# LRU gate products of a four-layer decoder step: from one fp32 matmul each to three fp32r matmuls, moved behind the block's last chunk

## The chip, the cores and the metric

The kernel runs on one core of one Trainium2 chip. The metric is the device time of one launch in microseconds (us). Below, PE is TensorE, ACT is ScalarE, DVE is VectorE, POOL is GpSimd, and SP is the engine that issues most of the DMAs.

## The reference, cut to what matters

One inference step of a decoder with four layers, for a prompt of 1024 tokens and 8 single-token samples (together T = 1032 columns), all in fp32. The layers are retention, differential attention, RG-LRU, and retention again. The change touches the RG-LRU layer (layer 2), which computes

```
xb, g  = split(h @ w_in, 2)                         # 1024 -> 2 x 1536
xconv  = conv_b + sum(xc[:, k:k+T] * conv_w[k] for k in range(4))
r      = sigmoid(einsum('btnc,ncd->btnd', xconv by 12 blocks of 128, wa) + ba)
i      = sigmoid(einsum('btnc,ncd->btnd', xconv by 12 blocks of 128, wx) + bx)
log_a  = -8 * r * softplus(-lambda);   a = exp(log_a)
b      = sqrt(-expm1(2 * log_a)) * (i * xconv)
hs     = scan: hs[t] = a[t] * hs[t-1] + b[t]
out    = (hs * silu(g)) @ w_out
```

The two einsums with wa and wx are the gate products: for each of 12 blocks two 128 x 128 matrices, applied to 128 channels x 1032 columns.

## The kernel before, in words

Activations lie transposed: 128 channels on the partitions, 1032 tokens along the free dimension, cut into three chunks of 384, 384 and 264 columns. A "unit" is one 128-column slice of a weight matrix. Each large product is made of three fp32r matmuls per 128-row tile of the contraction: high weight by high activation, high by low, low by high. For that, ACT copies a unit's weights into Wh (split_hi, line 232, two halves) and POOL subtracts to get Wl (split_lo, line 241, two halves). PE then runs unit_chunk (lines 285 to 287): 8 tiles x 3 = 24 matmuls for one chunk of one unit. The output goes to one of two PSUM banks in turn, bank (j + c) % 2 for unit j and chunk c, so a chunk can begin only when the chunk before the last one has been read out (semaphore unit_ev).

The RG-LRU layer runs 12 blocks. In block n PE goes through six chunks, s = 0 to 5: s = 0, 1, 2 are the block's x unit (j = 0), s = 3, 4, 5 are its g unit (j = 1). Behind s = 4 PE runs the six gate products of the block (line 1860), each one fp32 matmul of 384 or 264 columns with the conv's output xcv as moving operand, into banks 2 to 7. The profile shows each of them as two MATMUL records. They wait for the conv (l_xc).

Every engine works through its own list in program order. What each does for block n:

- ACT (lru_act): split_hi of the g unit; copies chunks 0 to 2 of the x unit to xpad (line 1893); split_hi of the next block's x unit; tanh of g chunks 0 and 1 (g_tanh, line 1882); then gates_act: six tanh of the gate products (line 1910), exp (1914), tanh (1915), g_tanh(2), and a sqrt (1919) that waits for DVE.
- DVE (lru_dve): copies the parameters (1962); waits for xpad; three small copies (1967 to 1969); the conv, four taps (1974 to 1979); g_mul(0) and g_mul(1) (line 1989), which read the g chunks out of PSUM and so free the banks; then states: gm (2004), 2005, 2006, g_mul(2), 2011 to 2013, the scan (2014), and three copies (2017 to 2019).
- POOL (lru_pool): split_lo of block n's g unit, split_lo of the next x unit, then product(n) (line 2041), which waits for the scan. So product(n - 1) stands ahead of split_lo of block n's g unit, which PE needs for s = 3.
- SP (lru_sp): stores the product to DRAM (1801), loads the gate weights two blocks ahead (1805), and the two next weight units (224).

In the last block the states part is taken out of the block and runs inside the output stage (tail), and DVE and ACT go on with the first tiles of the output stage.

Of the kernel before, what the change touches and what calls it, by code (L numbers as in the profile page):

```python
# [15 lines left out]
P = 128  # L16
# [129 lines left out]
def trunk(nc, A, LAYERS=4):  # L146
    ctx = ExitStack()
    with ctx:
        def sb(name, shape, dt=F32):
            return ctx.enter_context(nc.sbuf_tensor(name, shape, dt))  # L150

        def sem(name):
            return ctx.enter_context(nc.semaphore(name))
# [14 lines left out]
        eps_t = sb("eps_t", [P, 1])  # L168
        ptab = sb("ptab", [1, NS * PAGES], I32)
        ASZ = 22984  # L170
        arena_t = sb("arena", [P, ASZ])
        psum = ctx.enter_context(nc.psum_tensor("psum", [P, 8, 512], F32))
        bank = [psum[:, i, :] for i in range(8)]
        on_d = nc.dram_tensor("scratch_on", (2 * KT, P, T), F32, kind="Internal").ap()
# [6 lines left out]

        def arena():
            return Arena(arena_t[:, :], ASZ)


        w_loaded = sems("w_loaded", 2)
# [410 lines left out]
        def prior(n):  # L597
            return n + 1

        def done(n):  # L600
            return n + 2
# [1177 lines left out]
        wax = al.take(2, 2, P)  # L1779
        sp_ = [al.take(LRU_B) for _ in range(6)]  # L1780
        tmp_s = al.take(NS)

        l_ld, l_set, l_z = sem("l_ld"), sem("l_set"), sem("l_z")
        l_xc = sem("l_xc")
        l_gt, l_tg = sem("l_gt"), sem("l_tg")

        l_at, l_m, l_sq, l_h = sem("l_at"), sem("l_m"), sem("l_sq"), sem("l_h")
# [1 line left out]
        l_wl = sems("l_wl", 2)  # L1789
        l_pr, l_hst, l_ost = sem("l_pr"), sem("l_hst"), sem("l_ost")  # L1790
        l_oev = sem("l_oev")
        CREDITS += [(x, 1) for x in (l_xc, l_tg, l_at, l_m, l_sq, l_h, l_th, l_pr)] + [(l_gt, 12)]
        CREDITS += [(x, 16) for x in (l_hst,)]
        LU, LF = UNIT_AT[2], FILL_AT[2]

# [48 lines left out]
            sp.wait_ge(l_ost, 16)  # L1844

        def lru_pe(pe):
            def block(n, slot, pair, first=False):
                unit, n1, n2, n3, n6 = lru_at(n)
                for s in range(6):
                    if not (first and s < NC_):  # L1850
                        unit_chunk(pe, unit, s // NC_, s % NC_, LF)
                    if s == 4:
                        pe.wait_ge(l_set, 1)
                        pe.wait_ge(l_xc, done(n1.at(0)))
                        pe.wait_ge(l_wl[slot], pair * 32 + 32)
                        pe.wait_ge(l_tg, prior(n6.at(0)))
                        for c in range(NC_):
                            c0, w = CHUNKS[c]
                            for x in range(2):
                                nc.tensor.matmul(bank[2 + 3 * x + c][:, 0:w], wax[:, slot, x, :], xcv[:, c0:c0 + w],  # L1860
                                                 start=True, stop=True).then_inc(l_gt, 1)

            block(0, 0, 0, True)
            block(1, 1, 0)
            for i in range(1, LRU_B // 2):
                block(i * 2, 0, i)
                block(i * 2 + 1, 1, i)
            out_pe(pe, 2, LU + LRU_IN, [(6, 0), (7, KT)], LAST == 2)

        def lru_setup_act(act):  # L1870
# [3 lines left out]
        def lru_act(act):  # L1874
            def block(n, first=False, last=False):
                unit, n1, n2, n3, n6 = lru_at(n)

                def g_tanh(c):
                    c0, w = CHUNKS[c]
                    act.wait_ge(unit_ps, ps_val(unit.at(1), c))  # L1880
                    act.wait_ge(l_pr, prior(n1.at(0)))
                    act.activation(lg[:, c0:c0 + w], unit_bank(1, c)[:, 0:w], ACT.Tanh, scale=0.5).then_inc(l_th, 1)

                if not first:
                    split_hi(act, unit, unit, 1)
                act.wait_ge(l_xc, prior(n1.at(0)))
                for c in range(NC_):
                    c0, w = CHUNKS[c]
                    act.wait_ge(unit_ps, ps_val(unit.at(0), c))
                    wp = min(w, SEQ - c0)  # L1890
                    if wp < w:
                        act.activation(xs8, unit_bank(0, c)[:, wp:w], ACT.Copy)
                    act.activation(xpad[:, 3 + c0:3 + c0 + wp], unit_bank(0, c)[:, 0:wp], ACT.Copy).then_inc(unit_ev, 1)
                split_hi(act, unit, unit, 2)
                g_tanh(0)
                g_tanh(1)
                if last:
                    g_tanh(2)
                    fill_high(act, FILL_AT[2] + 1, 0)
                    return  # L1900
                gates_act(n, g_tanh)
                act.wait_ge(unit_ev, ev_val(unit.at(1), 2))

            def gates_act(n, g_tanh=None):
                unit, n1, n2, n3, n6 = lru_at(n)
                for c in range(NC_):
                    c0, w = CHUNKS[c]
                    for x in range(2):
                        act.wait_ge(l_gt, n6.at(2 * c + x) + 13)
                        act.activation((gtr, gti)[x][:, c0:c0 + w], bank[2 + 3 * x + c][:, 0:w], ACT.Tanh, scale=0.5,  # L1910
                                       bias=lp[:, LBA + x:LBA + x + 1]).then_inc(l_tg, 1)
                act.wait_ge(l_tg, done(n6.at(5)))
                act.wait_ge(l_h, prior(n1.at(0)))
                act.activation(ga, gtr, ACT.Exp, scale=lp[:, LNY:LNY + 1], bias=lp[:, LNY:LNY + 1])
                act.activation(gtr, gtr, ACT.Tanh, scale=lp[:, LY:LY + 1], bias=lp[:, LY:LY + 1]).then_inc(l_at, 1)
                if g_tanh is not None:
                    g_tanh(2)
                act.wait_ge(l_m, done(n1.at(0)))
                act.activation(gm, gm, ACT.Sqrt, scale=0.25).then_inc(l_sq, 1)

            block(0, True)
            for n in range(1, LRU_B - 1):
                block(n)
            block(LRU_B - 1, last=True)

            def tail(act):
                gates_act(LRU_B - 1)

            def states(act):
                act.wait_ge(l_oev, 1)  # L1930
                act.dma_start(A["lru_cols"], lout.rearrange("p n c -> p (n c)")).then_inc(l_ost, 16)

            out_act(act, 2, LU + LRU_IN, LU + LRU_IN, [(6, 0), (7, KT)], LAST == 2, beside={5: tail, 8: states}, begun=True)
# [23 lines left out]
        def lru_dve(dve, ch):  # L1957
            ch.link(nc.vector.memset(xpad[:, 0:3], 0.0))

            def block(n, last=False):  # L1960
# [29 lines left out]
                                                   unit_bank(1, c)[:, 0:w], ALU.add, ALU.mult).then_inc(unit_ev, 1)  # L1990

                g_mul(0)
                g_mul(1)
                if last:
                    stage_dve(dve, stage_of(2), FILL_AT[2] + 1, 0, 0.5, 0)
                    g_mul(2)
                    stage_dve(dve, stage_of(2), FILL_AT[2] + 1, 0, 0.5, 1)
                    return
                states(n, g_mul)

            def states(n, g_mul=None):
                unit, n1, n2, n3, n6 = lru_at(n)
                dve.wait_ge(l_at, done(n1.at(0)))
                ch.link(nc.vector.tensor_tensor(gm, ga, ga, ALU.mult))
                nc.vector.scalar_tensor_tensor(gm, gm, 1.0, gtr, ALU.add, ALU.mult).then_inc(l_m, 1)
                ch.link(nc.vector.scalar_tensor_tensor(gti, gti, 1.0, xcv, ALU.add, ALU.mult))
                if g_mul is not None:
                    g_mul(2)
                dve.wait_ge(l_sq, done(n1.at(0)))
                dve.wait_ge(l_pr, prior(n1.at(0)))  # L2010
                nc.vector.tensor_tensor(tmp_s, ga[:, SEQ:T], lp[:, LH0:LH0 + NS], ALU.mult)
                ch.link(nc.vector.tensor_tensor(gti, gti, gm, ALU.mult))
                nc.vector.tensor_tensor(hb[:, SEQ:T], tmp_s, gti[:, SEQ:T], ALU.add)
                nc.vector.tensor_tensor_scan(hb[:, 0:SEQ], ga[:, 0:SEQ], gti[:, 0:SEQ], 0.0, ALU.mult, ALU.add)\
                  .then_inc(l_h, 1)
                dve.wait_ge(l_h, done(n1.at(0)))
                nc.vector.tensor_copy(lo[:, OHS:OHS + NS], hb[:, SEQ:T])
                ch.link(nc.vector.tensor_copy(lo[:, OH:OH + 1], hb[:, SEQ - 1:SEQ]))
                ch.link(nc.vector.tensor_copy(lout[:, bass.ds(n, 1), :].rearrange("p a c -> p (a c)"), lo))
# [10 lines left out]
            out_dve(dve, ch, 2, LU + LRU_IN, [(6, 0), (7, KT)], LAST == 2, 0.5, beside={5: tail}, begun=True)  # L2030

        def lru_pool(pool):
            def block(n, js):
                for j in js:
                    split_lo(pool, Pos(LU, n, 2), j + 1)
                product(n)

            def product(n):
                pool.wait_ge(l_h, done(n))
                pool.wait_ge(l_hst, n * 16 + 16)  # L2040
                pool.tensor_tensor(pb, hb, lg, ALU.mult).then_inc(l_pr, 1)

            block(0, (1,))
            for n in range(1, LRU_B - 1):
                block(n, (0, 1))
            for j in range(2):
                split_lo(pool, Pos(LU, LRU_B - 1, 2), j + 1)
            out_pool(pool, 2, LU + LRU_IN, [(6, 0), (7, KT)], LAST == 2, beside={3: lambda: product(LRU_B - 1)})


# [117 lines left out]
```

## Time and profile before

| | us |
|---|---|
| median of 3 runs | 3280.51 (3278.51 to 3281.19) |
| the profiled execution, its own time | 3279.73 |
| its span | 3277.9 |
| PE busy | 3150.1 (96%) |
| DVE busy | 1359.8 (41%) |
| ACT busy | 1197.6 (37%) |
| POOL busy | 560.3 (17%) |
| mean granted TensorE clock | 0.983 of full |

All times in rows are us from the start of the span. "Busy" of an engine is the time in which it has an instruction running; on PE, matmuls are pipelined, so that the time of one record is longer than the distance from one start to the next. The RG-LRU blocks lie between 1837 and 2160 us.

### The profile page before, as it was taken

To read this page: it belongs to the slowest core of one execution; us is meant where nothing else is said; L and a number is where in the kernel's file an instruction comes from. 1 tells how busy PE (TensorE), PEld (TensorE's weight loads), DVE (VectorE), ACT (ScalarE), POOL (GpSimd) and SP (SyncE) were. 2 spreads that over 40 slices of the span, in tenths; PEclk is the share of its full clock that TensorE was granted. 3 is DMA by queue.
4 is the path that set the end of the run, shared out by engine and by line. 5 is a ranking of instruction groups with operands and counts; after the bars stand their busy time and mean duration, and the time that the engine had idled before them with its cause. 6 is when DMAs were issued, how large, how long until landed. Compare 5 with 4: busy or idle time off the path is not lost.

```text
span 3277.9 us, 50860 instructions
## 1 busy us (share of the span) xinstructions
PE 3150.1 (96%) x19786; PEld 2806.0 (86%) x19786; DVE 1359.8 (41%) x3416; ACT 1197.6 (37%) x2501; POOL 560.3 (17%) x432
## 2 busy tenths in 40 slices
PE   6999999999998999999979899989899999999999
PEld 5979798887997888888859899979797979898799
DVE  3241513226344444444445677753524151322631
ACT  3232323223234555554543555532323232322421
POOL 1112021110211111011101222322111211111021
PEclk8999999999999999999989999989999999999999
DMA  5848586676323444444453122232144242424632
GB/s 168 251 151 248 167 241 195 205 247 202 128 60 115 142 139 149 149 142 142 149 185 93 34 63 64 63 108 60 44 128 125 86 149 89 145 83 157 218 126 81
DMA packets 529297, 450.24 MB, mean 137 GB/s; under 512 B 24802, under 2 KB 464098, under 8 KB 529058
## 3 DMA queue, kind: packets, MB, share of 16 engines
q1 hardware_dynamic: 422978, 325.24, 32.0%
q10 hardware_dynamic: 106080, 121.74, 10.9%
q8 instruction: 159, 2.61, 0.3%
q14 instruction: 80, 0.66, 0.1%
HBM read 348.05 MB, written 165.97 MB: 157 GB/s over the span
## 4 chain that ended last, share of the span: by engine, by line
PE 85%; DVE 7%; ACT 3%; issue 2%; DMA 2%; SPq 0%; POOL 0%; ACTq 0%; DVEq 0%
PE psum L285 21%; PE psum L286 21%; PE psum L287 21%; PE psum L918 3%; PE psum L914 3%; PE psum L1321 2%; PE psum L1348 2%; DVE Hl L325 2%; PE psum L910 2%; DVE hraw L369 2%; PE psum L893 1%; PE psum L1337 1%; DVE hraw L419 1%; PE psum L1860 1%; PE psum L1391 1%
## 5 line engine op out<-in xcount | busy, mean ns | idle before, releaser
L285 PE MATMUL psum<-Hh,Wh 128*128 128x384 f32 (+1 forms) x4896 | 1634.7, 334 | 84.7 <-DVE Hl L325 27.3
L286 PE MATMUL psum<-Hl,Wh 128*128 128x384 f32 (+1 forms) x4896 | 1575.8, 322 | 0.0
L287 PE MATMUL psum<-Hh,Wl 128*128 128x384 f32 (+1 forms) x4896 | 1575.2, 322 | 0.0
L285 PEld LDWEIGHTS psum<-Hh,Wh 128*128 128x128 f32 x4896 | 931.9, 190 | 137.5 <-issue 50.6
L241 POOL TENSOR_TENSOR Wl<-wraw,Wh 128x512 fp32r<-128x512 f32 (+1 forms) x416 | 531.7, 1299 | 2521.0 <-ACT Wh L232 2519.9
L286 PEld LDWEIGHTS psum<-Hl,Wh 128*128 128x128 f32 x4896 | 933.0, 191 | 6.2 <-issue 0.3
L287 PEld LDWEIGHTS psum<-Hh,Wl 128*128 128x128 f32 x4896 | 930.7, 190 | 0.0
L232 ACT ACTIVATE Wh<-wraw 128x512 fp32r<-128x512 f32 (+1 forms) x416 | 235.3, 616 | 266.6 <-PE psum L287 150.4
L427 DVE TENSOR_TENSOR xT<-psum,xT 128x384 f32<-128x384 f32 x168 | 86.3, 514 | 293.2 <-PE psum L287 292.5
L318 ACT ACTIVATE Hh<-hraw 128x384 fp32r<-128x384 f32 (+1 forms) x252 | 116.5, 489 | 145.3 <-DVE hraw L419 74.2
L973 ACT ACTIVATE hraw<-psum 128x384 f32<-128x384 f32 (+1 forms) x96 | 44.0, 458 | 315.3 <-PE psum L287 315.3
L1095 DVE SCALAR_TENSOR_TENSOR arena<-arena 128x512 f32<-128x512 f32 x128 | 102.3, 850 | 110.3 <-ACT arena L1008 110.3
L1059 DVE COPY arena<-psum 128x384 f32<-128x384 f32 (+1 forms) x96 | 48.6, 506 | 211.9 <-PE psum L893 211.9
L1589 ACT ACTIVATE arena<-arena 128x256 f32<-128x256 f32 (+7 forms) x128 | 98.2, 769 | 86.5 <-DVE arena L1654 86.3
L325 DVE TENSOR_TENSOR Hl<-hraw,Hh 128x384 fp32r<-128x384 f32 (+1 forms) x252 | 119.4, 509 | 14.4 <-ACT Hh L318 13.9
L918 PE MATMUL psum<-arena 128*128 128x512 f32 x256 | 120.3, 592 | 0.0
L979 ACT ACTIVATE arena<-psum 128x384 f32<-128x384 f32 (+1 forms) x96 | 44.0, 458 | 208.8 <-PE psum L287 208.8
L1054 DVE TENSOR_SCALAR arena<-psum,arena 128x384 f32<-128x384 f32 (+1 forms) x48 | 27.5, 574 | 211.3 <-PE psum L893 211.3
L575 DVE TENSOR_SCALAR arena<-arena 128x1 f32<-128x1 f32 x72 | 11.1, 154 | 250.2 <-ACT hraw L1003 250.2
L1650 DVE CUSTOM_DVE_ANT_0 arena<-psum,arena 128x256 f32<-128x256 f32 (+7 forms) x128 | 91.9, 754 | 50.0 <-PE psum L1321 48.5
L914 PE MATMUL psum<-arena 128*128 128x512 f32 x224 | 105.3, 592 | 0.0
L918 PEld LDWEIGHTS psum<-arena 128*128 128x128 f32 x256 | 48.6, 190 | 61.2 <-issue 61.2
(200 smaller groups left out, 2864.9 us busy)
## 6 DMA issues: line engine op xcount, KB each, us to landing
wraw<-in_ret_w_in SPq DMA_DIRECT2D x96, 512.0 KB, 4.3
scratch_kc<-in_cache_kt SPq DMA_DIRECT2D x64, 512.0 KB, 6.4
scratch_vc<-in_cache_vt SPq DMA_DIRECT2D x64, 512.0 KB, 6.8
arena<-in_state_ret ACTq DMA_DIRECT2D x64, 512.0 KB, 7.0
out_ret_state_sample<-arena ACTq DMA_DIRECT2D x64, 512.0 KB, 5.1
arena<-scratch_kc SPq DMA_DIRECT2D x64, 512.0 KB, 4.3
arena<-scratch_vc SPq DMA_DIRECT2D x64, 512.0 KB, 4.4
scratch_on<-arena ACTq DMA_DIRECT2D x78, 256.0 KB, 2.4
```

Source lines behind the costliest of these rows:

```text
L232: act.activation(Wh[:, j % 2, x], wraw[:, j % 2, x], ACT.Copy).then_inc(w_hi, 1)
L241: pool.tensor_tensor(Wl[:, j % 2, x], wraw[:, j % 2, x], Wh[:, j % 2, x].bitcast(F32), ALU.subtract)\
L285: nc.tensor.matmul(out, hi, xh, start=(k == 0), stop=False)
L286: nc.tensor.matmul(out, hi, xl, start=False, stop=False)
L287: last = nc.tensor.matmul(out, lo, xh, start=False, stop=(k == kt - 1))
L318: act.activation(Hh[:, k, c0:c0 + w], hraw[:, n % HR, 0:w], ACT.Copy).then_inc(h_hi, 1)
L325: nc.vector.tensor_tensor(Hl[:, k, c0:c0 + w], hraw[:, n % HR, 0:w], Hh[:, k, c0:c0 + w].bitcast(F32), ALU.subtract).then_inc(h_lo, 1)
L914: last = nc.tensor.matmul(OB[:, :], qdT[:, r % 2, x, :], St[:, x, :], start=False, stop=(x == 1))
L918: last = nc.tensor.matmul(sbk[:, :], ktok[:, r, x * P:(x + 1) * P], vtok[:, r, :], start=True, stop=True)
L1095: last = nc.vector.scalar_tensor_tensor(sring[:, b % 4, x, :], vbr[:, b % 4, :], kT[:, x, SEQ + b:SEQ + b + 1], sring[:, b % 4, x, :], ALU ...
L1589: act.activation(x, x, ACT.Exp, bias=nm2[:, s % 2, m:m + 1], accum_out=(l8[:, s:s + 1], l1[:, s % 2:s % 2 + 1])[m]).then_inc(d_ex, 1)
L1650: nc.vector.tensor_tensor_reduce(out=(S0[t % 3], S1[t % 2])[m][:, 0:W], in0=SSC[m][:, 0:W], in1=strip[:, SEQ - W:SEQ], scale=1.0, scalar=- ...
```

## The change

- Two fp32r copies of xcv (xch, xcl) and of the block's two gate matrices (wxh, wxl) are placed in the arena of SBUF.
- ACT makes wxh (128 x 256) behind split_hi of the g unit, and xch (128 x 1032) behind g_tanh(0) once the conv is done. DVE makes xcl (128 x 1032) behind g_mul(0), once xch is done. POOL makes wxl (128 x 256) between the two split_lo of a block.
- PE runs the gate products behind s = 5, no longer behind s = 4, each as three fp32r matmuls (18 in all) in place of one fp32 matmul.
- g_tanh(2) on ACT now stands ahead of the six gate tanh, and g_mul(2) on DVE ahead of states.
- ACT's wait at a block's end for the last unit_ev is gone.

```diff
-                    if s == 4:
+                    if s == 5:
                         pe.wait_ge(l_set, 1)
-                        pe.wait_ge(l_xc, done(n1.at(0)))
-                        pe.wait_ge(l_wl[slot], pair * 32 + 32)
+                        pe.wait_ge(l_wlo, done(n1.at(0)))
+                        pe.wait_ge(l_xl, done(n1.at(0)))
                         pe.wait_ge(l_tg, prior(n6.at(0)))
...
-                                nc.tensor.matmul(bank[2 + 3 * x + c][:, 0:w], wax[:, slot, x, :], xcv[:, c0:c0 + w],
-                                                 start=True, stop=True).then_inc(l_gt, 1)
+                                out = bank[2 + 3 * x + c][:, 0:w]
+                                nc.tensor.matmul(out, wxh[:, x, :], xch[:, c0:c0 + w], start=True, stop=False)
+                                nc.tensor.matmul(out, wxh[:, x, :], xcl[:, c0:c0 + w], start=False, stop=False)
+                                nc.tensor.matmul(out, wxl[:, x, :], xch[:, c0:c0 + w], start=False, stop=True)\
+                                    .then_inc(l_gt, 1)
...
                 if not first:
                     split_hi(act, unit, unit, 1)
+                act.wait_ge(l_wl[n % 2], n // 2 * 32 + 32)
+                act.activation(wxh, wax[:, n % 2, :, :], ACT.Copy).then_inc(l_wh, 1)
...
                 g_tanh(0)
+                act.wait_ge(l_xc, done(n1.at(0)))
+                act.activation(xch, xcv, ACT.Copy).then_inc(l_xh, 1)
                 g_tanh(1)
+                g_tanh(2)
                 if last:
-                    g_tanh(2)
                     fill_high(act, FILL_AT[2] + 1, 0)
                     return
-                gates_act(n, g_tanh)
-                act.wait_ge(unit_ev, ev_val(unit.at(1), 2))
+                gates_act(n)
...
                 g_mul(0)
+                dve.wait_ge(l_xh, done(n1.at(0)))
+                nc.vector.tensor_tensor(xcl, xcv, xch.bitcast(F32), ALU.subtract).then_inc(l_xl, 1)
                 g_mul(1)
...
-                states(n, g_mul)
+                g_mul(2)
+                states(n)
...
+            def gate_lo(n):
+                pool.wait_ge(l_wh, done(n))
+                pool.tensor_tensor(wxl, wax[:, n % 2, :, :], wxh.bitcast(F32), ALU.subtract).then_inc(l_wlo, 1)
+
             def block(n, js):
                 for j in js:
                     split_lo(pool, Pos(LU, n, 2), j + 1)
+                    if j == js[0]:
+                        gate_lo(n)
                 product(n)
```

## Rows read from the trace of the kernel before

**Rows 1.** The page: busy time, share of span and instructions of PE.
```profile
PE 3150.1 (96%) x19786; PEld 2806.0 (86%) x19786; DVE 1359.8 (41%) x3416; ACT 1197.6 (37%) x2501; POOL 560.3 (17%) x432
```
**Rows 2.** Busy time by stretch, one block: length, PE, PEld, DVE, ACT, POOL, clock, DMA.
```profile
1986.10:2013.30 27.20, 26.78 (x156) 24.85 (x156) 20.44 (x27) 14.14 (x23) 7.45 (x5) 1.00 0.22 63
```
**Rows 3.** PE's timeline, 1962 to 1990: start, length, engine, line, count, [idle before].
```profile
1962.41 0.48 PE L285 MATMUL psum<-Hh,Wh 128*128 128x264 f32 x1
1965.51 0.34 PE L285 MATMUL psum<-Hh,Wh 128*128 128x384 f32 x1
1969.54 0.34 PE L287 MATMUL psum<-Hh,Wl 128*128 128x384 f32 x1
1970.01 0.41 PE L285 MATMUL psum<-Hh,Wh 128*128 128x384 f32 x1
1977.33 0.41 PE L285 MATMUL psum<-Hh,Wh 128*128 128x384 f32 x1
1986.25 3.71 PE L1860 MATMUL psum<-arena 128*128 128x384 f32 x12 [0.28 <-issue]
1989.61 0.48 PE L285 MATMUL psum<-Hh,Wh 128*128 128x264 f32 x1
```
**Rows 4.** DVE's timeline, 1965 to 1988.
```profile
1965.75 1.24 DVE L2004 TENSOR_TENSOR arena<-arena 128x1032 f32<-128x1032 f32 x1 [5.35 <-ACT arena L1915]
1969.44 0.43 DVE L1989 SCALAR_TENSOR_TENSOR arena<-arena,psum 128x264 f32<-128x264 f32 x1
1971.21 2.28 DVE L2014 TENSOR_TENSOR_SCAN arena<-arena 128x1024 f32<-128x1024 f32 x1
1976.05 1.22 DVE L1962 COPY arena<-arena 128x41 f32<-128x41 f32 x1
1986.08 1.21 DVE L1989 SCALAR_TENSOR_TENSOR arena<-arena,psum 128x384 f32<-128x384 f32 x2
```
**Rows 5.** DVE's timeline one block earlier.
```profile
1944.50 2.28 DVE L2014 TENSOR_TENSOR_SCAN arena<-arena 128x1024 f32<-128x1024 f32 x1
1958.20 0.54 DVE L1989 SCALAR_TENSOR_TENSOR arena<-arena,psum 128x384 f32<-128x384 f32 x1
```
**Rows 6.** POOL's timeline: the split_lo of a g unit.
```profile
1975.94 2.52 POOL L241 TENSOR_TENSOR Wl<-wraw,Wh 128x512 fp32r<-128x512 f32 x2
```
**Rows 7.** ACT's timeline, 1959 to 1988.
```profile
1959.97 3.32 ACT L1910 ACTIVATE arena<-psum,arena 128x384 f32<-128x384 f32 x6 [0.15 <-PE psum L1860]
1969.90 1.16 ACT L232 ACTIVATE Wh<-wraw 128x512 fp32r<-128x512 f32 x2 [0.54 <-PE psum L287]
1987.18 1.23 ACT L1910 ACTIVATE arena<-psum,arena 128x384 f32<-128x384 f32 x2 [0.67 <-PE psum L1860]
```
**Rows 8.** PE's timeline: the first matmul behind four of its gaps.
```profile
989.86 0.45 PE L285 MATMUL psum<-Hh,Wh 128*128 128x384 f32 x1 [1.78 <-POOL Wl L241]
2154.86 0.56 PE L285 MATMUL psum<-Hh,Wh 128*128 128x264 f32 x1 [4.34 <-DVE arena L1989]
2162.05 0.41 PE L285 MATMUL psum<-Hh,Wh 128*128 128x384 f32 x1 [1.57 <-DVE Hl L325]
3089.18 0.66 PE L285 MATMUL psum<-Hh,Wh 128*128 128x384 f32 x1 [2.65 <-DVE Hl L325]
```
**Rows 9.** Stretches behind three of them, as in rows 2; the clock is third from the end.
```profile
989.80:993.20 3.40, 3.34 (x19) 3.34 (x20) 2.85 (x3) 1.73 (x5) 3.22 (x4) 1.00 0.02 0
2154.80:2160.40 5.60, 5.54 (x24) 5.34 (x24) 1.36 (x4) 0.00 (x0) 0.00 (x0) 0.50 0.31 94
3089.10:3092.50 3.40, 3.32 (x10) 3.17 (x11) 3.40 (x8) 1.66 (x5) 0.00 (x0) 0.51 0.80 251
```
**Rows 10.** DVE's timeline: block 0's g_mul(0) and scan, block 10's scan.
```profile
1851.62 0.55 DVE L1989 SCALAR_TENSOR_TENSOR arena<-arena,psum 128x384 f32<-128x384 f32 x1
1863.95 2.28 DVE L2014 TENSOR_TENSOR_SCAN arena<-arena 128x1024 f32<-128x1024 f32 x1
2132.25 2.28 DVE L2014 TENSOR_TENSOR_SCAN arena<-arena 128x1024 f32<-128x1024 f32 x1
```

More of the change, by code:

```diff
@@ L170, in trunk @@
         ASZ = 22984
+        arena_at = (nc.sbuf_base + 31) // 32 * 32
         arena_t = sb("arena", [P, ASZ])
+        assert nc.sbuf_base == arena_at + 4 * ASZ
         psum = ctx.enter_context(nc.psum_tensor("psum", [P, 8, 512], F32))
@@ L183, in arena, with take_r @@
             return Arena(arena_t[:, :], ASZ)
+        def take_r(name, base, al, *shape):
+            n, at = int(np.prod(shape)), base + 4 * al.at
+            assert at % 32 == 0
+            al.take(n)
+            v = nc.alloc_sbuf_tensor_at(name, [P, n], F32R, offset=at, align_bytes=32)[:, :]
+            if len(shape) == 1:
+                return v
+            kw = {"abcd"[i]: shape[i] for i in range(1, len(shape))}
+            names = " ".join("abcd"[:len(shape)])
+            return v.rearrange(f"p ({names}) -> p {names}", **kw)
         w_loaded = sems("w_loaded", 2)
@@ L1781, in trunk @@
         tmp_s = al.take(NS)
+        al.at = (al.at + 7) // 8 * 8
+        xch, xcl = take_r("xch", arena_at, al, T), take_r("xcl", arena_at, al, T)
+        wxh, wxl = take_r("wxh", arena_at, al, 2, P), take_r("wxl", arena_at, al, 2, P)
         l_ld, l_set, l_z = sem("l_ld"), sem("l_set"), sem("l_z")
-        l_xc = sem("l_xc")
+        l_xc, l_xh, l_xl = sem("l_xc"), sem("l_xh"), sem("l_xl")
+        l_wh, l_wlo = sem("l_wh"), sem("l_wlo")
         l_gt, l_tg = sem("l_gt"), sem("l_tg")
@@ L1791, in trunk @@
         l_oev = sem("l_oev")
-        CREDITS += [(x, 1) for x in (l_xc, l_tg, l_at, l_m, l_sq, l_h, l_th, l_pr)] + [(l_gt, 12)]
+        CREDITS += [(x, 1) for x in (l_xc, l_xh, l_xl, l_wh, l_wlo, l_tg, l_at, l_m, l_sq, l_h, l_th, l_pr)] + [(l_gt, 12)]
         CREDITS += [(x, 16) for x in (l_hst,)]
@@ L1846, in lru_pe, with block @@
         def lru_pe(pe):
-            def block(n, slot, pair, first=False):
+            def block(n, first=False):
                 unit, n1, n2, n3, n6 = lru_at(n)
@@ L1859, in block @@
                             for x in range(2):
-                                nc.tensor.matmul(bank[2 + 3 * x + c][:, 0:w], wax[:, slot, x, :], xcv[:, c0:c0 + w],
-                                                 start=True, stop=True).then_inc(l_gt, 1)
[L1863 to L1867, printed above, removed]
+                                out = bank[2 + 3 * x + c][:, 0:w]
[3 more added lines that the diff above has]
+                                    .then_inc(l_gt, 1)
+            block(0, True)
+            for n in range(1, LRU_B):
+                block(n)
             out_pe(pe, 2, LU + LRU_IN, [(6, 0), (7, KT)], LAST == 2)
@@ L1895, in block, with gates_act @@
                 g_tanh(0)
+                act.wait_ge(l_xc, done(n1.at(0)))
+                act.activation(xch, xcv, ACT.Copy).then_inc(l_xh, 1)
                 g_tanh(1)
+                g_tanh(2)
                 if last:
-                    g_tanh(2)
                     fill_high(act, FILL_AT[2] + 1, 0)
                     return
-                gates_act(n, g_tanh)
-                act.wait_ge(unit_ev, ev_val(unit.at(1), 2))
-            def gates_act(n, g_tanh=None):
+                gates_act(n)
+            def gates_act(n):
                 unit, n1, n2, n3, n6 = lru_at(n)
@@ L1915, in gates_act @@
                 act.activation(gtr, gtr, ACT.Tanh, scale=lp[:, LY:LY + 1], bias=lp[:, LY:LY + 1]).then_inc(l_at, 1)
-                if g_tanh is not None:
-                    g_tanh(2)
                 act.wait_ge(l_m, done(n1.at(0)))
@@ L1998, in block, with states @@
                     return
-                states(n, g_mul)
-            def states(n, g_mul=None):
+                g_mul(2)
+                states(n)
+            def states(n):
                 unit, n1, n2, n3, n6 = lru_at(n)
@@ L2006, in states @@
                 ch.link(nc.vector.scalar_tensor_tensor(gti, gti, 1.0, xcv, ALU.add, ALU.mult))
-                if g_mul is not None:
-                    g_mul(2)
                 dve.wait_ge(l_sq, done(n1.at(0)))
@@ L2047, in lru_pool @@
                 split_lo(pool, Pos(LU, LRU_B - 1, 2), j + 1)
+                if j == 0:
+                    gate_lo(LRU_B - 1)
             out_pool(pool, 2, LU + LRU_IN, [(6, 0), (7, KT)], LAST == 2, beside={3: lambda: product(LRU_B - 1)})
```

## The prediction

> **What bounds the kernel now.** The page first: PE is busy for 96% of the span [rows 1], and a stretch of one LRU block says the same, 26.78 of 27.20 us [rows 2]. That would make PE's own work the only thing to price. The timelines of one block, laid side by side, say more. PE has two small gaps per block: s = 0 starts at 1965.51, its last matmul at 1969.54, 0.175 us behind each other, so it could end at 1969.71, but s = 1 starts at 1970.01; and the gate products start 0.28 us late at 1986.25 [rows 3]. The first gap is g_mul(2), which DVE ran at 1969.44 [rows 4]. The second is the conv, behind which DVE took g_mul(0) at 1986.08 [rows 4].
>
> These short gaps are the visible end of a ring over three engines, and the reader should follow it once round, from the end of one scan to the end of the next (1971.21 + 2.28 = 1973.49 [rows 4]): DVE's copies and conv up to g_mul(0) at 1986.08, 12.59 us; gate products 0.17 later at 1986.25 [rows 3]; first gate tanh at 1987.18, 0.93 later [rows 7]; from first gate tanh to L2004 1965.75 - 1959.97 = 5.78 us [rows 4, 7]; from L2004 to the scan's end 1973.49 - 1965.75 = 7.74 us [rows 4]. Sum 27.21 us: the 27.2 us of that block [rows 2]. One block earlier the scan ended at 1946.78 and g_mul(0) started at 1958.20 [rows 5], 11.42 us, and the ring had 26.0 us, less than PE's own work (26.6, below). Ten blocks took 2134.53 - 1866.23 = 268.3 us between scan ends [rows 10], 26.83 each. So the ring is as long as PE's work already, and whatever is put into it counts in full.
>
> **What the change does to PE's work.** The six fp32 products, twelve records, take from 1986.25 to 1989.61, 3.36 us; s = 5, 24 matmuls of 264 columns, from 1962.41 to 1965.51, 3.10 us, 0.129 each [rows 3]. New: 12 matmuls of 384 columns at 0.175 and 6 of 264 at 0.129, 2.87 us: 0.49 us less. g_mul(2) ahead of states takes the gap of 0.30 us away. PE's work per block becomes 4.20 (s = 0) + 7.32 (s = 1, 2, from 1970.01 to 1977.33) + 8.64 (s = 3, 4, from 1977.33 to 1985.97) + 3.10 (s = 5) + 2.87 = 26.13 us [rows 3]; with 3.36 for the gate products it is 26.62 now.
>
> **What it does to the ring.** s = 5 writes the bank of s = 3, so it waits for g_mul(0), and g_mul(0) stands behind the conv on DVE. Today the gate products cover that wait, since they need only the conv. Now s = 5 stands between conv and gate products, and everything behind them waits for it. Step by step, S being the scan's end:
>
> 1. S to the conv's end: 12.59 us, plus what wxl costs. POOL's new subtraction is 128 x 256; half of a 128 x 512 one (2.52 / 2 [rows 6]) is 0.63 us, bounded by nothing and one half's 1.26. It stands behind POOL's split_lo that ends at 1978.46, and DVE's small copies wait for POOL: a copy of 41 columns took 1.22 us and ended at 1977.27, as the first half of split_lo did at 1977.20 [rows 4, 6]. The bounds are 0 (DVE slips through between) and 1.3; I take 0.6, by the half that it has to do, since the copy of 41 columns waited for POOL's end. 13.2 us.
> 2. g_mul(0) 0.55 us [rows 5], then 0.14 us to PE (from 1969.44 + 0.43 to 1970.01 [rows 3, 4]): s = 5 starts at S + 13.9.
> 3. The other way to s = 5 is PE's: s = 3 waits for POOL, which runs product and half a split_lo first; it started at 1977.33, S + 3.84, and s = 3, 4 take 8.64: S + 12.5 [rows 3, 6]. At the full clock this is hidden by 1.4 us.
> 4. The clock. In the new block s = 0 starts 2.87 us behind P (the start of the gate products), s = 2 could start at P + 11.4, but its bank waits for ACT: split_hi, which started 4.15 us behind L2004 (1969.90 - 1965.75 [rows 4, 7]), then takes 1.16, the new wxh about 0.4 and the first xpad copy about 0.5 (from the 0.58 of a 128 x 512 copy [rows 7]). That is P + 12.8 at most, by the steps below. s = 2 ends by P + 15.8, and s = 3 can start only at S + 3.84, which is P + 17.9 there. So PE idles about 1.2 and then 2.2 us in each block. Behind a gap of 1.78 us the granted clock was 1.00; behind 2.65 and 4.34 us it was 0.51 over 3.4 us and 0.50 over 5.6 us (1.2 in place of 2.4 GHz) [rows 8, 9]. My two gaps together are nearer to the latter. At 3.4 us of half clock s = 3 and 4 end 1.7 us later: S + 14.2, past DVE's 13.9. I take 14.1, since the fall may miss a block.
> 5. s = 5: 3.10 us. P = S + 17.2. The fp32r parts are ready: xch and xcl, 1.24 us each if as long as L2004, which has the same 1032 columns [rows 4], are done 2.7 us behind the conv with the hand-over, s = 5 ends 3.8 us behind it.
> 6. P to the first gate tanh: 0.93 less the difference of three records of 0.175 against two of 0.28 (3.36 / 12), 0.85 us. g_tanh(2) fits in front. Then 5.78 us to L2004, and 7.74 us without g_mul(2) (0.35 us, its 0.43 [rows 4] less the overlap with its neighbours), 7.39, to the scan's end. ACT's sqrt doesn't come later than now, since its table load no longer stands behind g_tanh(2).
>
> The new ring: 14.1 + 3.1 + 0.85 + 5.78 + 7.39 = 31.2 us against 26.83, **4.4 us a block more**; ten of them 43.9 us.
>
> Ahead of them, block 0: g_mul(0) at 1851.62 + 0.6 + 0.69 is 1852.9; s = 5 ends at 1856.0; + 0.85 + 5.78 + 7.39 is 1870.0, against 1866.2: 3.8 us. Behind them, block 11: s = 5 waits there for output weights and started at 2154.86, 20.3 us behind block 10's scan; that stays. The gate products, before in that idle time, now follow: 2.87 us, of which the 1.57 us gap before 2162.05 [rows 8] hides most; I take 1.0 (0 to 2.9). The xcl of 1.24 us lies in DVE's time of waiting. Sum: 43.9 + 3.8 + 1.0 = 48.7 us on the profiled 3279.73, which stands 0.8 us under the median of the runs, is 3328.4. **Forecast: 3328 us**, slower by 1.5%.
>
> **A rule of the Trainium skill on step 1.** The rows show DVE copies that end with POOL's instruction [rows 4, 6]. The Trainium skill, page "SBUF — State Buffer", section "SBUF: two separate sides", says that the port pair which DVE and GpSimd share is an exclusive lock held for a whole instruction, also for a DVE instruction with two SBUF inputs against a GpSimd one that reads SBUF. The trace agrees with the copies (1.22 us for 41 columns). By that rule POOL's new subtraction costs the ring its whole 0.63 us; without it nothing, and the sum would be 6 us lower at full weight.
>
> **Rivals.** (a) *The clock holds and the conv meets POOL once, as in rows 5*: s = 5 starts at S + 11.42 + 0.6 + 0.69 = 12.7, the ring is 29.8, ten give +30, total 3315; without the cost of wxl 12.5 us by step 3 and 3312. For it: the mean of 26.83 says that many blocks now are like rows 5. Against it: wxl shifts the third tap by 0.6 us onto POOL's second split_lo, and the gaps in PE ask for the low clock. (b) *The clock stays down longer*: 5.6 us at 0.50 costs 2.8 us, s = 5 starts at S + 15.3, ring 32.4, total 3340. For it: the 4.34 us gap, and two gaps a block. (c) *Faster*: PE's work decides, 26.13 us, so 0.7 less for each block, total 3272. It decides once the ring is under 26.1 us; the ring of today without s = 5 in it is 26.0 to 27.2, so DVE would have to be off it, for instance if g_mul(0) didn't wait behind the conv. In the code it does. (d) *No change*: saving and added wait cancel, 3280; nothing points to it. (e) *Slower by less*, 3287 to 3309: by step 3 the ring is at least 12.5 + 3.1 + 0.85 + 5.78 + 7.39 = 29.6 us whatever DVE does, so one of the legs behind s = 5 would have to be shorter than its rows.
>
> **How the numbers follow.** Forecast and its near neighbourhood (3320 to 3336) 0.55; (a) 0.20; (b) 0.13; (e) 0.04; (c) 0.05; (d) 0.03. The range that leaves out (c), (d), (e) and the far end of (b): 3309 to 3343. About 0.2% (6.6 us) is what a measurement can tell here: faster 0.05, same 0.03, slower 0.92.
>
> **What would show it.** In the changed kernel's trace: 31 us from one scan end to the next; idle PE of about 2 us before s = 3, released by POOL's L241, with a clock of 0.5 behind it in most blocks; s = 5 starting within 1 us of g_mul(0); 18 gate matmuls in 2.9 us; g_mul(2) costing PE nothing. Step 2 is wrong if s = 5 starts before the conv ends. Step 4 is wrong if the clock stays at 1.00 through the layer. The whole is wrong if DVE is idle for long before the conv, since then the ring isn't closed.

## The result, and the profile after

The changed kernel takes 3316.45 us, median of 4 runs (3313.28 to 3317.21); the kernel before took 3279.51 us in the same comparison. The ratio is 1.0112, 95% interval 1.0099 to 1.0124: slower by 1.1%. Forecast was 3328, range 3309 to 3343. The time lies in the range, but 12 us under the forecast and under its near neighbourhood (3320 to 3336). The profiled execution took 3313.28 us, its span is 3311.5 us: 33.6 us more than the span before.

The page of the changed kernel shows how little the totals tell. PE has no more work than before [rows 1]; the added DVE and ACT time looks small:

```profile
PE 3149.3 (95%) x19858; PEld 2820.4 (85%) x19858; DVE 1389.8 (42%) x3428; ACT 1209.1 (37%) x2525; POOL 566.9 (17%) x444
```

DVE's timeline of the changed kernel, from one scan end to the next (L2035 is the scan, L1999 a tap of the conv, L2009 g_mul, L2014 the new xcl, L2027 the first instruction of states). It is to be laid beside [rows 4]:

```profile
2012.52 2.28 DVE L2035 TENSOR_TENSOR_SCAN arena<-arena 128x1024 f32<-128x1024 f32 x1
2017.34 1.19 DVE L1982 COPY arena<-arena 128x41 f32<-128x41 f32 x1
2018.56 1.20 DVE L1987 COPY arena<-arena 128x3 f32<-128x3 f32 x1
2019.82 0.85 DVE L1994 TENSOR_SCALAR arena<-arena 128x8 f32<-128x8 f32 x1
2025.41 2.39 DVE L1999 SCALAR_TENSOR_TENSOR arena<-arena 128x1024 f32<-128x1024 f32 x1
2027.72 0.54 DVE L2009 SCALAR_TENSOR_TENSOR arena<-arena,psum 128x384 f32<-128x384 f32 x1
2028.93 1.23 DVE L2014 TENSOR_TENSOR xcl<-arena,xch 128x1032 fp32r<-128x1032 f32 x1 [0.67 <-ACT xch L1918]
2032.16 0.43 DVE L2009 SCALAR_TENSOR_TENSOR arena<-arena,psum 128x264 f32<-128x264 f32 x1 [1.53 <-ACT arena L1901]
2037.62 1.23 DVE L2027 TENSOR_TENSOR arena<-arena 128x1032 f32<-128x1032 f32 x1 [5.03 <-ACT arena L1937]
2042.74 2.28 DVE L2035 TENSOR_TENSOR_SCAN arena<-arena 128x1024 f32<-128x1024 f32 x1
```

PE's timeline of the changed kernel: the first matmul of s = 3 behind its gap, of s = 5, and of the gate products in the same block; and s = 5 of another block, with the gap that g_mul(0) leaves:

```profile
2018.59 0.41 PE L299 MATMUL psum<-Hh,Wh 128*128 128x384 f32 x1 [2.59 <-issue]
2028.62 0.28 PE L299 MATMUL psum<-Hh,Wh 128*128 128x264 f32 x1
2031.54 0.34 PE L1879 MATMUL psum<-xch,wxh 128*128 128x384 f32 x1
...
1907.70 0.36 PE L299 MATMUL psum<-Hh,Wh 128*128 128x264 f32 x1 [0.80 <-DVE arena L2009]
```

ACT's timeline, the first gate tanh behind g_tanh(2), and POOL's, split_lo and wxl:

```profile
2031.74 0.39 ACT L1901 ACTIVATE arena<-psum 128x264 f32<-128x264 f32 x1 [2.42 <-PE psum L301]
2032.27 2.90 ACT L1932 ACTIVATE arena<-psum,arena 128x384 f32<-128x384 f32 x6
```
```profile
2017.23 2.51 POOL L255 TENSOR_TENSOR Wl<-wraw,Wh 128x512 fp32r<-128x512 f32 x2
2019.91 0.74 POOL L2056 TENSOR_TENSOR wxl<-arena,wxh 128x256 fp32r<-128x256 f32 x1 [0.18 <-POOL Wl L255]
```

The ring, the way from one scan's end to the next, can be read off: scan end 2014.80, g_mul(0) at 2027.72 (12.9 us), s = 5 at 2028.62 (13.8), gate products at 2031.54, first gate tanh at 2032.27, L2027 at 2037.62, scan end 2045.02. Added up, 13.82 to s = 5, 2.92 for it, 0.73 to the first gate tanh, 5.35 to L2027 and 7.40 to the scan's end make 30.22 us. All ten distances between scan ends lie between 29.7 and 30.2 us, but for one of 31.5; the first and the last scan of the ten:

```profile
1862.11 2.28 DVE L2035 TENSOR_TENSOR_SCAN arena<-arena 128x1024 f32<-128x1024 f32 x1
...
2164.42 2.28 DVE L2035 TENSOR_TENSOR_SCAN arena<-arena 128x1024 f32<-128x1024 f32 x1
```

That is 302.3 us for ten blocks, 30.23 each, against 268.3 [rows 10]: 34.0 us more, where the whole span grew by 33.6. The rest cancels: block 0 takes 3.0 more (first matmul of the layer at 1833.11, scan end 31.28 behind it; before 28.31), what stands behind block 10's scan 1.4 more, and the layers ahead of the LRU layer took 4.8 less in this execution, though the change doesn't touch them.

The clock in two stretches of 3.2 us behind the gap before s = 3, in two blocks of the changed kernel (third figure from the end, as in [rows 9]):

```profile
2020.10:2023.30 3.20, 3.20 (x12) 3.20 (x11) 3.13 (x6) 0.28 (x1) 0.55 (x1) 0.50 0.99 284
1868.20:1871.40 3.20, 3.20 (x19) 3.20 (x19) 3.17 (x7) 0.00 (x0) 1.86 (x2) 1.00 0.85 260
```

The gap is 2.6 us in both. In five of the ten rings a stretch of 3.4 us (in one of the five 6.8 us) ran at half clock, in the other five none.

### The profile page after: what moved, and what is told of

It is laid out like the page before. It is cut to its first block, busy times and chain, and to the rows that moved or that the text cites. A ratio compares the mean times of both kernels' runs of the same rounds, so it can differ in the third digit from the quotient of the medians.

```text
span 3311.5 us, 51056 instructions
## 1 busy us (share of the span) xinstructions
PE 3149.3 (95%) x19858; PEld 2820.4 (85%) x19858; DVE 1389.8 (42%) x3428; ACT 1209.1 (37%) x2525; POOL 566.9 (17%) x444
## 4 chain that ended last, share of the span: by engine, by line
PE 58%; DVE 10%; ACT 4%; issue 3%; DMA 1%; POOL 0%; SPq 0%; ACTq 0%; DVEq 0%
PE psum L299 15%; PE psum L300 14%; PE psum L301 14%; DVE Hl L339 2%; PE psum L1362 2%; PE psum L1335 2%; PE psum L932 2%; PE psum L928 1%; DVE hraw L383 1%; DVE hraw L433 1%; PE psum L1351 1%; ACT arena L1932 1%; PE psum L1405 1%; PE psum L1374 1%; PE psum L1470 1%
## 5 line engine op out<-in xcount | busy, mean ns | idle before, releaser
L339 DVE TENSOR_TENSOR Hl<-hraw,Hh 128x384 fp32r<-128x384 f32 (+1 forms) x252 | 119.5, 510 | 12.9 <-ACT Hh L332 12.4
```

What stands on the lines that cost most here:

```text
L339: nc.vector.tensor_tensor(Hl[:, k, c0:c0 + w], hraw[:, n % HR, 0:w], Hh[:, k, c0:c0 + w].bitcast(F32), ALU.subtract).then_inc(h_lo, 1)
```

## The experiments

Two walls stand before s = 5: DVE (conv, then g_mul(0)), and PE (s = 3 waits for POOL, then s = 3 and 4). The first runs take one part of the change at a time, the next take one wall away at a time. In the table, "parts" are the high and low copies with their three matmuls, and "ring" is the mean of ten distances between scan ends in the run's trace (26.83 in the kernel before). The layers ahead shift single totals by some us, so the ring carries the verdicts.

| run | edit | median us | ratio (95%) | ring us |
|---|---|---|---|---|
| changed kernel | | 3316.45 | 1.0112 (1.0099 to 1.0124) | 30.23 |
| e1 | fp32 products behind s = 5 | 3320.13 | 1.0126 (1.0109 to 1.0143) | 30.74 |
| e2 | parts, products behind s = 4 | 3325.52 | 1.0139 (1.0122 to 1.0156) | 30.76 |
| e7 | tanh and multiplication first, alone | 3338.90 | 1.0175 (1.0158 to 1.0192) | 32.54 |
| e3 | own bank for s = 5 | 3312.09 | 1.0105 (1.0088 to 1.0121) | 29.79 |
| e4 | idle matmuls | 3314.38 | 1.0109 (1.0092 to 1.0126) | 30.00 |
| e10 | e3 and e4 | 3304.52 | 1.0068 (1.0051 to 1.0085) | 29.09 |
| e13 | e10, split_lo behind the conv | 3299.10 | 1.0059 (1.0044 to 1.0074) | 28.70 |
| e6 | no wxl | 3313.93 | 1.0107 (1.0090 to 1.0124) | 29.76 |
| e5 | POOL's order turned | 3353.23 | 1.0221 (1.0203 to 1.0238) | 33.96 |
| e8 | before, g_mul(2) earlier | 3279.35 | 1.0000 (0.9991 to 1.0010) | 26.78 |
| e12 | e8, split_lo behind the conv | 3276.84 | 0.9993 (0.9984 to 1.0002) | 26.68 |
| e14 | e12, short product | 3267.43 | 0.9970 (0.9957 to 0.9982) | 26.17 |

**One part of the change at a time.** e1 keeps the place and drops the parts:

```diff
-nc.tensor.matmul(out, wxh[:, x, :], xch[:, c0:c0 + w], start=True, stop=False)
...
+nc.tensor.matmul(out, wax[:, n % 2, x, :], xcv[:, c0:c0 + w], start=True, stop=True).then_inc(l_gt, 1)
```

> The gate products stand behind the block's last chunk as in the changed kernel, but each is one fp32 product again and the four high and low parts are gone. Theory (the ring: s = 5 waits for g_mul(0), which stands behind the conv, and the gate products wait for s = 5): scan to g_mul(0) 12.3 us without wxl, then 0.7 + 3.0 + 0.9 + 5.8 + 7.4, a ring of 30.1 us, total 3311 to 3319. Rival (the high and low parts are the loss, by ACT, DVE and POOL work in the ring): ring back to 27 us, total 3278 to 3285.

Ring 30.74, total 3320: one us above what was expected, and 35 above the rival. The high and low parts aren't the loss. g_mul(0) came 11.3 to 12.5 us behind the scan here, earlier than in the changed kernel, yet the first gate tanh stood at 17.55 to 17.58 us in all ten rings: PE was the last one each time, since all ten had 3.4 us at half clock.

e2 keeps the parts and undoes the place:

```diff
-                    if s == 5:
+                    if s == 4:
...
-                g_tanh(2)
...
+                gates_act(n, g_tanh)
```

> The fp32r parts and three matmuls of the changed kernel stay, the gate products stand behind s = 4 again, and the tanh and multiplication of chunk 2 stand where they were before. Theory: s = 5 is out of the ring, but xch and xcl are in it, since nothing lies between conv and gate products that could hide them: 12.9 + 2.7 + 0.8 + 5.4 + 7.7 = 29.5 us, total 3302 to 3310. Rival (the place alone is the loss): ring under 27.3 us, total 3275 to 3285.

Ring 30.76, total 3325: the ring is closed by xch and xcl instead, as expected, but 15 us over the upper end of what I had. PE waits 3.2 us in front of the gate products in each block but one (2.3), and in eight of ten the clock falls there, but in one of the two others the gap was 3.2 us as well. I had left the low clock out of the sum. PE's timeline of this run, and the clock behind the gap:

```profile
2006.77 0.66 PE L1879 MATMUL psum<-xch,wxh 128*128 128x384 f32 x1 [3.18 <-DVE xcl L2017]
```
```profile
2007.00:2012.00 5.00, 5.00 (x18) 5.00 (x19) 0.00 (x0) 2.68 (x5) 0.00 (x0) 0.50 0.00 0
```

Its two rings without low clock had 28.7 us (g_mul(0) came 0.8 us earlier in it) and 29.6 us, and the second is the 29.5 expected; the others had 30.6 to 31.9.

e7 makes only the third part of the change, in the kernel before (g_tanh(2) ahead of gates_act, g_mul(2) ahead of states):

> The kernel before with only the third part of the change: the tanh and multiplication of chunk 2 stand ahead of the six gate tanh and of states, while the fp32 products stay behind s = 4. Theory (whatever puts s = 5 ahead of the gate tanh puts it into the ring): 11.5 to 12.6 us to the conv's end, 0.2 + 3.4 gate products, 3.0 for s = 5, 0.6 for g_tanh(2), then 5.3 and 7.4: ring 29.9 to 31.9, total 3308 to 3335. Rival (only the place of the products matters): ring under 27.3, total 3277 to 3284.

Ring 32.54, total 3339, somewhat over the upper ends: it puts s = 5 in front of the gate tanh, on top of the fp32 gate products. Five of its rings took 31.8 us. In four the low clock fell on s = 3 and 4 behind a gap of 2.9 us, and they took 33.2 to 34.5. The terms of my sum, added again, give 31.4 to 32.5 and not 29.9 to 31.9. So the place (with the tanh first, e1), the parts alone (e2) and the tanh first alone (e7) cost 3.9, 3.9 and 5.7 us a block, and all together 3.4: in the changed kernel s = 5 hides xch and xcl, and the tanh of chunk 2 lies where PE has just finished it. The parts suit each other; what is left to cost is s = 5 ahead of the gate tanh. No run moves the products behind s = 5 and leaves the tanh of chunk 2 where it was.

**The two walls.** e3 lets s = 5 write bank 2, and the first gate product bank 1:

```diff
-            return bank[(j + c) % 2]
+            return bank[2] if own and (j, c) == (1, 2) else bank[(j + c) % 2]
...
+            return bank[1 if own and x + c == 0 else 2 + 3 * x + c]
```

> The changed kernel, with s = 5 of blocks 0 to 10 in PSUM bank 2 and the first gate product in bank 1, so that s = 5 no longer waits for g_mul(0). Theory: s = 5 starts when PE gets there, 12.5 us behind the scan, the gate products at 15.6, when xcl is ready too; ring 15.7 + 0.8 + 5.4 + 7.4 = 29.3 us in place of 30.2, total 3304 to 3310. Rival (the wait for the bank costs nothing since PE arrives as late as g_mul(0) anyway): ring 30.2, total 3313 to 3318.

Two kinds of rings, and nothing between but one of 29.15. A ring without and the next with low clock, PE to clock as in [rows 2]:

```profile
1898.70:1927.20 28.50, 25.78 (x163) 25.31 (x162) 20.73 (x26) 14.96 (x24) 9.12 (x6) 1.00 0.21 61
1927.30:1957.50 30.20, 27.48 (x164) 27.01 (x164) 22.62 (x27) 15.10 (x24) 8.36 (x6) 0.94 0.19 57
```

The total of 3312 us lies between the two ranges expected. At the full clock the ring fell to 28.65 us; in the seven rings with low clock it stayed at 30.2, since PE itself is as late as g_mul(0) was.

e4 keeps the bank's wait and the clock up:

```diff
+                    if s == NC_ and not first:
+                        pe.wait_ge(l_tg, prior(n6.at(0)))
+                        for i in range(14):
+                            nc.tensor.matmul(bank[2][:, 0:384], Hh[:, 0, 0:P], Hh[:, 0, 0:384], start=True, stop=True)
```

> The changed kernel, with 14 idle matmuls of 384 columns into bank 2 ahead of s = 3 in blocks 1 to 11, 2.45 us in the 2.6 us gap in which PE waits for POOL. Their output is overwritten and not used. Theory (g_mul(0) is as late as PE at the low clock): the clock stays at 1.00 in the blocks, blocks that had 3.4 us at half clock lose 0.1 to 0.2 us of ring, the one with 6.8 us goes from 31.5 to 30.1, total 3311 to 3315. Rival (the low clock is a main part of the loss): ring under 29.7 us, total below 3310.

The clock stood at 1.00 in all ten blocks, and eight of ten rings at 30.1 us, bound by g_mul(0):

```profile
1932.91 0.41 PE L299 MATMUL psum<-Hh,Wh 128*128 128x384 f32 x1 [0.22 <-issue]
1942.73 0.36 PE L299 MATMUL psum<-Hh,Wh 128*128 128x264 f32 x1 [1.17 <-DVE arena L2013]
```

Each wall hides the other, so I ran both edits together:

> The own bank for s = 5 and the 14 idle matmuls ahead of s = 3 together, on the changed kernel. Their output is not used. Theory (two walls stand at the same place, g_mul(0) at 13.6 us behind the scan and PE at the low clock at 14.2; taking either away alone leaves the other): both gone, each block has the 28.65 to 29.15 us that the own bank alone gave at the full clock, total 3297 to 3304. Rival (the two add up, 4 us and 2 us): total 3309 to 3311.

Ring 29.09, total 3304.5, half a microsecond over the expected 3297 to 3304. Together they gave 1.14 us a block, where the two alone gave 0.44 and 0.23. What was left over 28.7 is xcl, late where g_mul(0) came 12.8 us or more behind the scan. The next run keeps POOL's next split_lo off the conv:

> The changed kernel with the own bank for s = 5, the 14 idle matmuls, and POOL's split_lo of the next x unit only behind the conv. Theory: g_mul(0) goes from 12.4 to 13.0 us behind the scan to 11.5 or less, then PE at the full clock is the last one and each block has 28.65 us; total 3295 to 3301. Rival (the conv isn't the wall once the bank is free): as the run without the last part, 29.1 us a block, 3300 to 3307.

All ten rings at 28.70 to 28.71 us, total 3299. That is now PE behind POOL: s = 3 starts 3.8 us behind the scan. g_mul(0) came at 11.2 to 12.5 us, in three rings clearly later than expected, since there it waited for g_tanh(0), which waits for the load of the next weights; it no longer mattered. So 1.5 us a block of the loss were the bank's wait, the low clock and the late conv. The other 2.0 us, from 26.7 to 28.7, are s = 5 itself: its 2.92 us are put into the way over scan, product, split_lo, s = 3 and s = 4, less the 0.9 us by which the legs behind it are shorter than before (0.11, 0.43 and 0.33).

e6 leaves out POOL's subtraction of 128 x 256:

> The changed kernel, with wxl made for block 0 only and used in all blocks, so the low part of the other blocks' gate matrices is wrong: POOL's 11 subtractions of 128 x 256 are left out. Theory: scan to g_mul(0) 12.3 in place of 12.9 us, blocks at the full clock lose 0.6 us of ring, blocks at the low clock nothing, since PE is the later one there: total 3311 to 3316. Rival (DVE passes POOL without loss): the ring stays, 3313 to 3318; the two differ in the row of g_mul(0), not in the total.

g_mul(0) came at 11.4 to 12.6 us, mean 11.7, in place of 12.0 to 13.0, mean 12.7; rings with low clock stayed at 30.2, the three others were 28.7, and the total of 3313.9 us lies in both ranges. wxl costs DVE 1.0 us on the mean, and the ring half of it. 0.6 us of that is L1994, which ends with wxl and takes 0.85 in place of 0.28 us in eight of ten blocks (in the two others L1995 takes 1.23 in place of 0.80). The rest comes from shifting the last tap onto POOL's next split_lo: with wxl seven of the ten convs met it twice (L1998 1.14 in place of 0.23 us, then L1999 2.39 in place of 1.28), without wxl none did more than once. L1994 in this run:

```profile
1991.53 0.28 DVE L1994 TENSOR_SCALAR arena<-arena 128x8 f32<-128x8 f32 x1
```

**A failure.** e5 makes POOL do the g unit's split_lo ahead of the product of the block before:

```diff
+                split_lo(pool, Pos(LU, n, 2), 1)
+                gate_lo(n)
+                product(n - 1)
+                split_lo(pool, Pos(LU, n, 2), 2)
```

> The changed kernel, with POOL's order turned: split_lo of a block's g unit and the making of wxl stand ahead of the product of the block before, no longer behind it. Theory (g_mul(0) is the wall, POOL's product only the second one): the gap before s = 3 goes, the conv meets less of POOL, but g_mul(0) can't come before g_tanh(0), which stands behind the weights' load on ACT, at 11.3 us behind the scan. s = 5 at 12.0, ring 28.5 us, up to 30 where PE's gap before s = 5 brings the low clock; total 3298 to 3312. Rival (the gap before s = 3 costs nothing of the ring): ring 30.2, total 3313 to 3318.

Both were wrong: 3353 us, ring 33.96, 3.7 us above the changed kernel. The gap before s = 3 did go. But product moved 2 us back, and with it SP's store, behind which the next weights' loads stand, and behind these ACT's split_hi and g_tanh(0): g_mul(0) at 13.0 to 13.4 us. I had read g_tanh(0) as fixed at 11.3. POOL's split_lo also ran into the states: from L2027 to the scan's end 8.38 us in place of 7.41. Then PE's one gap, 5.1 to 5.5 us, brought 6.8 us of half clock in every block. The half clock is the larger part of the loss. In the block shown s = 5 starts 13.95 us behind the scan, hardly later than in the changed kernel (13.82, where PE was the last one). But s = 5 takes 5.4 us at half clock in place of 2.9, the step to the first gate tanh 1.0 in place of 0.7, and the states 8.38 in place of 7.41:

```profile
2018.97 0.56 PE L299 MATMUL psum<-Hh,Wh 128*128 128x264 f32 x1 [5.30 <-DVE arena L2009]
```
```profile
2018.30:2024.90 6.60, 5.93 (x26) 5.96 (x27) 2.22 (x3) 1.54 (x3) 0.17 (x1) 0.50 0.00 0
```

**The kernel before, seen again.** e8 and e12 use what the rings showed:

```diff
+                if g_mul is not None:
+                    g_mul(2)
                 ch.link(nc.vector.scalar_tensor_tensor(gti, gti, 1.0, xcv, ALU.add, ALU.mult))
-                if g_mul is not None:
-                    g_mul(2)
...
+                    if j == 1:
+                        pool.wait_ge(l_xc, done(n))
```

> The kernel before, with g_mul(2) one DVE instruction earlier (ahead of L2006 in place of behind it). Theory: the sum of DVE's work in the ring stays, and the gap of 0.30 us before s = 1 goes: blocks bound by PE (7 of 10) fall from 26.67 to 26.4 us, those with 27.2 us stay; total 2 us less, 3276 to 3279. Rival (that gap isn't in anybody's way): 3279 to 3281.

> As e8, and POOL takes the split_lo of the next x unit only when the conv of the block is done. Theory: the conv no longer meets that split_lo and ends 10.4 to 10.8 us behind the scan, so all blocks are bound by PE's work: 26.35 us, total 3272 to 3277, below both kernels. Rival (the conv's 11.4 us in most blocks already hide it): 3276 to 3280.

In e8 the gap of 0.30 us before s = 1 went, and one of 0.34 us before s = 3 came; the blocks stayed at 26.69 us and the total at 3279.4, so the theory was wrong and the rival right. In e12 the rings of 27.2 went too and all ten had 26.66 to 26.69 us, not 26.35. PE's gap before s = 3 in e12:

```profile
1948.38 0.41 PE L285 MATMUL psum<-Hh,Wh 128*128 128x384 f32 x1 [0.34 <-issue]
```

The total of 3276.8 is 3 us under the kernel before, but its interval takes in 1. So something else holds 26.68. The next run, e14, is e12 with a short product:

```diff
-                pool.tensor_tensor(pb, hb, lg, ALU.mult).then_inc(l_pr, 1)
+                    pool.tensor_tensor(pb[:, 0:8], hb[:, 0:8], lg[:, 0:8], ALU.mult).then_inc(l_pr, 1)
```

> As e12, with POOL's product of blocks 1 to 10 cut to 8 of 1032 columns, so that the stored gated states of these blocks are wrong. Theory (with the conv out of the way, the kernel before is held by a second ring, scan, product, half a split_lo, s = 3, s = 4, gate products, tanh, states: 3.84 + 8.6 + 0.8 + 5.78 + 7.74 = 26.7 us, and not by PE's own work): the gap of 0.34 us before s = 3 goes and the block falls to PE's 26.35 us, total 3270 to 3276. Rival (26.68 us is PE's work): blocks stay at 26.68 us, total 3275 to 3279.

The gap went, and nine of the ten rings (all behind a short product) fell to 26.11 or 26.12 us, below the 26.35 that I had expected:

```profile
1938.70 2.28 DVE L2014 TENSOR_TENSOR_SCAN arena<-arena 128x1024 f32<-128x1024 f32 x1
1964.81 2.28 DVE L2014 TENSOR_TENSOR_SCAN arena<-arena 128x1024 f32<-128x1024 f32 x1
```

The total is 3267.4 us, ratio 0.9970 (0.9957 to 0.9982), also under its range. It leaves work out, so it is no version to use. But PE has no gap left in these blocks: from start to start s = 0 to 4 take 4.20, 4.21, 2.91, 4.20 and 4.21 us, the products 3.28 and s = 5 3.10. The conv ends earlier too behind a short product, but in e12 PE waited for it in no block. So PE's own work with fp32 products is 26.11 us a block, and the kernel before was held by a second ring over POOL. Of the versions that do all the work, e12 is the fastest measured, 1.2% under the changed kernel and not told apart from the kernel before.

## Why the prediction was right, and where it was off

**The ring (steps 1 to 3): right as a mechanism, step 1 half a microsecond long.** S to g_mul(0) was forecast at 13.2, measured 12.0 to 13.0, mean 12.7. Two errors stand against each other there. The 12.59 us came from one of three late blocks [rows 4]; the mean of the ten blocks before was 11.8. And wxl cost 1.0 us (e6), where I had 0.6. s = 3 was forecast at S + 3.84, measured 3.78; s = 5 starts right behind g_mul(0) in the rings at the full clock, at 13.2 to 13.7 where step 2 had 13.9. e3, e10 and e13 take the bank's wait away and show its price. The copies of DVE that end with POOL's instruction are there again: 41 columns in 1.19 us, 3 columns in 1.20 us, and L1994, 8 columns, in 0.85 us, ending with wxl's 0.74.

**"The ring is as long as PE's work" (opening part): right in its end, wrong in its reason.** I read the blocks of 26.67 us as bound by PE's work, 26.62. e12 and e14 showed PE's work at 26.11 and a second ring, scan, product, half a split_lo, s = 3 and 4, gate products, states, of 26.68 us. I had the leg S + 3.84 in step 3 and didn't close the ring with it. Rival (c), 26.13 us of PE's work, was out of reach for that reason too: with the fp32r products PE would need about half a microsecond less still, and no ring was near. The 26.62 were too long since the legs were read from start to start in a block in which PE waited inside them: s = 1 and 2 7.32 for 7.12 us, s = 3 and 4 8.64 for 8.41.

**Step 4, the clock: right that it can make PE the last one, wrong in the gaps and in the count.** The forecast had two gaps, 1.2 us before s = 2 and 2.2 before s = 3. The first didn't come (0.14 us): ACT started its xpad copies 10.95 us behind P (2012.26 - 2001.31), and s = 2 started at P + 11.6, where the forecast had the first copy done only at P + 12.8. There was one gap, of 2.6 us, and the clock fell behind five of ten, not nearly all. It doesn't matter much by itself: with 3.4 us of it s = 5 starts at S + 13.8, with 6.8 us at 15.0, without it at 13.2 to 13.7, since the walls are nearly equally late (e4). Term 14.1, measured 13.8 on the mean. The forecast also read too much out of the gap of 1.78 us with the full clock [rows 8]: the kernel before has another gap of 1.78 us, behind which the clock was at half. So the length of the gap alone doesn't tell, and which of the blocks fall is left open. Its rows:

```profile
1819.19 0.53 PE L285 MATMUL psum<-Hh,Wh 128*128 128x384 f32 x1 [1.78 <-POOL Wl L241]
```
```profile
1819.50:1822.70 3.20, 3.20 (x11) 3.20 (x11) 3.02 (x3) 1.55 (x4) 3.02 (x3) 0.50 0.28 82
```

**Steps 5 and 6: three legs sized too long.** s = 5: 2.92 us, not 3.10; the longer one had been read behind fp32 products, and it takes 3.10 again in e7 and e14, where it stands behind them, and 2.91 in e1, where it doesn't. Gate products to first tanh: 0.73, not 0.85 (the terms given there make 0.90). First tanh to states: 5.35, not 5.78; six tanh took 3.32 us before since each waited for its fp32 product [rows 7], and 2.90 now, a gain of the change that I didn't price. e1 has 3.31 with fp32 products just ahead of the tanh, and e7 2.74 with fp32 products that were done long before. Together with step 4 that is 0.28 + 0.18 + 0.12 + 0.43 = 1.0 us a block and 10 us of the 15 by which the profiled execution was under the forecast. The other 5 are the layers ahead, which the change doesn't touch, so that part of the miss is chance. Scan leg: 7.39 forecast, 7.40 measured.

**Rivals.** The time is that of rival (a), 3315, but its way isn't, so that agreement is chance: the conv met POOL's next split_lo twice in seven of ten rings, g_mul(0) came at 12.4 or later in nine, and the clock fell in half of them. In two of the nine it was the wait for g_tanh(0), which stands behind the load of the next weights, that made g_mul(0) late; the forecast had no such wall:

```profile
1907.00 0.56 DVE L2009 SCALAR_TENSOR_TENSOR arena<-arena,psum 128x384 f32<-128x384 f32 x1 [1.57 <-ACT arena L1901]
```

What made the total small were the legs behind s = 5, which rival (a) had as long as the forecast. By the same legs (e) had a floor of 29.6 us a block; e3 and e13 have 28.65 to 28.7.

**Ends.** Block 0: 3.8 forecast, 3.0 measured. Block 11: 1.0 forecast. Up to the gap of 8.63 us that the output stage has in both traces (2204.56 before, 2237.64 now) 0.9 us came on top, but s = 5 of that block started 0.9 us later too, 21.2 us behind the scan, where I had it unmoved. The other 0.5 of the 1.4 us came later and isn't explained.

## What to carry to other kernels

Where engines hand work round in program order, close the rings: follow each way from one instruction to its next instance, and compare their lengths with the busiest engine's work. Work that is moved into the closed ring costs its whole length, however busy PE seems: here the 2.92 us of s = 5. And when two walls stand at nearly the same place, taking one away shows little (0.44 and 0.23 us here, 1.14 together): take both away before you call either harmless.

## What the runs showed of the hardware

- The granted clock fell behind gaps of 2.6 us in some blocks and not in others of the same shape (0.50 and 1.00 in the fences above), and behind all ten gaps of 2.8 us in e1 and of 5.1 to 5.5 us in e5, but behind only eight of nine of 3.2 us in e2. The kernel before never fell in its ten LRU blocks, with gaps of at most 0.3 us. 14 matmuls whose output nobody uses kept it at 1.00 (e4).
- Three fp32r matmuls of 384 columns take 0.53 us of PE (2.92 us for 24 of 264 columns, 0.122 each), so six products take 2.83 us against 3.36 in fp32 [rows 3] (3.28 in e1, e12 and e14).
- A DVE instruction that meets one of POOL takes longer: the last tap of the conv 2.39 us beside split_lo, 1.28 without, and L1994 0.85 us beside wxl, 0.28 in e6.
